# Meta keys join the other keys' columns in the prompt attention of tiles 1 to 7

## The reference, cut to what the change touches

One step of a streaming encoder layer: RWKV-7 time mixing and multi-head latent attention run side by side on a prompt of 1024 tokens, with 16 meta tokens in front, and on a decoding batch; an MLP follows. The prompt's attention lets each block of 128 queries see the meta keys and all keys of its own and earlier chunks.

## Time and profile before

| what | value |
|---|---|
| median of 3 runs | 1978.33 us (1974.82 to 1984.16) |
| the profiled execution's own time | 1968.48 us |
| its span in the trace | 1966.7 us |
| TensorE busy (share of the span) | 1822.9 us (93%) |
| VectorE busy | 944.6 us (48%) |
| ScalarE busy | 674.8 us (34%) |
| GpSimd busy | 339.6 us (17%) |
| mean granted TensorE clock | 0.961 of full speed |
| tiles 1 to 8 of the prompt phase in the span | about 369 to 920 us |

### The profile page before, as it was taken

One profiled execution on the slowest core, in us unless ns is written; L12 is line 12 of the kernel. 1 busy time (PEld: TensorE's weight loads), 2 busy tenths in 40 slices (PEclk: granted clock), 3 DMA queues, 4 the chain that ended last, 5 costly groups with the idle time before them and its releaser, 6 DMA issues. The chain is left out here.

```text
span 1966.7 us, 39859 instructions
## 1 busy us (share of the span) xinstructions
PE 1822.9 (93%) x16777; PEld 1558.3 (79%) x16777; DVE 944.6 (48%) x1827; ACT 674.8 (34%) x1351; POOL 339.6 (17%) x328
## 2 busy tenths in 40 slices
PE   6999996899889988988779999999999999999997
PEld 5999993576667666666668889999999999999996
DVE  7610125657776666664243654333553333643335
ACT  2221212344454454543222133333433333433331
POOL 0000003333223213121100413111023111131110
PEclk9999995899999999997789999999999999999998
DMA  5552220111011011011426134444344444344441
GB/s 187 184 190 97 74 95 13 50 47 61 22 62 61 16 47 60 16 47 36 123 85 249 65 97 128 128 128 128 110 138 148 128 128 128 118 146 134 126 127 64
DMA packets 168837, 196.32 MB, mean 100 GB/s; under 512 B 19714, under 2 KB 143258, under 8 KB 167668
## 3 DMA queue, kind: packets, MB, share of 16 engines
q1 hardware_dynamic: 166500, 186.35, 30.6%
q0 software_dynamic: 2192, 7.93, 1.0%
HBM read 165.82 MB, written 29.25 MB: 99 GB/s over the span
## 5 line engine op out<-in xcount | busy, mean ns | idle before, releaser
L766 DVE TENSOR_TENSOR c_wo_lo<-c_raw,c_wo_hi 128x1024 fp32r<-128x1024 f32 x94 | 115.2, 1225 | 454.8 <-ACT c_wo_hi L693 454.7
L912 PE MATMUL c_pY<-c_wo_hi,c_hl 128*128 128x512 f32 x564 | 221.3, 392 | 0.0
L912 PE MATMUL c_pY<-c_wo_lo,c_hh 128*128 128x512 f32 x564 | 221.1, 392 | 0.0
L912 PE MATMUL c_pY<-c_wo_hi,c_hh 128*128 128x512 f32 x564 | 220.4, 391 | 0.0
L693 ACT ACTIVATE c_wo_hi<-c_raw 128x1024 fp32r<-128x1024 f32 x94 | 99.7, 1061 | 325.3 <-PE c_pY L912 325.3
L653 POOL TENSOR_TENSOR c_hid<-c_relu 128x384 f32<-128x384 f32 x96 | 79.3, 826 | 669.7 <-ACT c_relu L708 669.7
L944 PE MATMUL c_pU<-c_zT_hi,c_wo_hi 128*128 128x384 f32 x768 | 151.3, 338 | 1.7 <-DVE c_zT_lo L761 1.6
L944 PE MATMUL c_pU<-c_zT_lo,c_wo_hi 128*128 128x384 f32 x768 | 148.6, 334 | 0.0
L944 PE MATMUL c_pU<-c_zT_hi,c_wo_lo 128*128 128x384 f32 x768 | 148.5, 334 | 0.0
L944 PEld LDWEIGHTS c_pU<-c_zT_hi,c_wo_hi 128*128 128x128 f32 x768 | 137.7, 188 | 10.2 <-DVE c_zT_lo L761 2.7
L944 PEld LDWEIGHTS c_pU<-c_zT_hi,c_wo_lo 128*128 128x128 f32 x768 | 134.5, 188 | 0.0
(11 more groups left out here) (458 smaller groups left out, 3326.8 us busy)
## 6 DMA issues: line engine op xcount, KB each, us to landing
c_raw<-w_down SPq DMA_DIRECT2D x96, 512.0 KB, 3.5
c_raw<-w_up SPq DMA_DIRECT2D x96, 512.0 KB, 4.7
scratch_p<-a_o SPq DMA_DIRECT2D x72, 154.0 KB, 1.8
m_pr<-w_in SPq DMA_DIRECT2D x8, 1232.0 KB, 7.2
m_pr<-scratch_p SPq DMA_DIRECT2D x8, 1232.0 KB, 5.3
m_prev<-scratch_p SPq DMA_DIRECT2D x7, 896.0 KB, 4.5
scratch_h<-m_ring POOLq DMA_DIRECT2D x9, 512.0 KB, 3.0
scratch_mix<-m_ring SPq DMA_DIRECT2D x9, 512.0 KB, 2.7
```

What stands on the lines that cost most here:

```text
L766: dve.tensor_tensor(row_lo[slot_of(U)], row_raw[U % 2][:, :], row_hi[slot_of(U)].bitcast(F32), ALU.subtract).then_inc(S("row_lo"), 1)
L912: last = pe.matmul(pY[2 * t + half][:, :], x, w[:, 512 * half:512 * half + 512], start=first and a == 0, stop=final and a == 2, skip_group ...
```

```diff
+        def folded(i):
+            return META + P * i <= SEQ
+        def first_key(i):
+            return 0 if folded(i) else META
+        def wide(i):
+            return META - first_key(i) + P * i
...
 # TensorE, step "score", v == 0
-                        bank = J.fill(pe, (i, "sm"))
-                        for h in range(HEADS):
-                            last = pe.matmul(bank[0:n, META * h:META * h + META], qT[0:QH, h, 0:n], kTall[0:QH, h, 0:META],
-                                             start=True, stop=True)
-                        J.filled(last)
+                        if not folded(i):
+                            bank = J.fill(pe, (i, "sm"))
+                            for h in range(HEADS):
+                                last = pe.matmul(bank[0:n, META * h:META * h + META], qT[0:QH, h, 0:n], kTall[0:QH, h, 0:META],
+                                                 start=True, stop=True)
+                            J.filled(last)
...
-                    for k0 in range(0, P * i, 512):
-                        k1 = min(k0 + 512, P * i)
-                        last = pe.matmul(SC[:, k0:k1], qT[:, v, :], kTall[:, v, META + k0:META + k1],
+                    for k0 in range(0, wide(i), 512):
+                        k1 = min(k0 + 512, wide(i))
+                        last = pe.matmul(SC[:, k0:k1], qT[:, v, :], kTall[:, v, first_key(i) + k0:first_key(i) + k1],
                                          start=True, stop=True)
...
 # TensorE, step "weights"
-                        turns(("PT", v, j), lambda b: [(b[:, P * x:P * x + P], Pb[v % 2][:, P * (t - 1):P * t])
+                        skip = META - first_key(i)
+                        turns(("PT", v, j), lambda b: [(b[:, P * x:P * x + P], Pb[v % 2][:, skip + P * (t - 1):skip + P * t])
                                                        for x, t in enumerate(group)])
...
 # GpSimd, step "turn"
                         pool.wait_ge(S("scored"), HEADS * (i - 1))
+                        pool.wait_ge(S("expm_done"), HEADS * (i - 1))
...
+                if s == "weights" and folded(i):
+                    pool.wait_ge(S("exp_done"), HEADS * (i - 1) + v + 1)
+                    if v == 0 and i >= 2:
+                        J.wait_filled(pool, (i - 1, "pmT"))
+                    pool.tensor_copy(pm[:, v, :], Pb[v % 2][:, 0:META]).then_inc(S("expm_done"), 1)
...
 # ScalarE, step "score"
-                if s == "score" and v == 0:
+                if s == "score" and v == 0 and not folded(i):
...
-                    act.activation(Pb[v % 2][:, 0:P * i], SC[:, 0:P * i], ACT.Exp, scale=SCALE, bias=nb[:, v:v + 1],
+                    if m >= 2:
+                        act.wait_ge(S("expm_done"), m - 1)
+                    act.activation(Pb[v % 2][:, 0:wide(i)], SC[:, 0:wide(i)], ACT.Exp, scale=SCALE, bias=nb[:, v:v + 1],
                                    accum_out=rs[:, v:v + 1]).then_inc(S("exp_done"), 1)
-                    act.activation(pm[:, v, :], sm[:, v, :], ACT.Exp, scale=SCALE, bias=nb[:, v:v + 1],
-                                   accum_out=rsm[:, v:v + 1]).then_inc(S("expm_done"), 1)
+                    if not folded(i):
+                        act.activation(pm[:, v, :], sm[:, v, :], ACT.Exp, scale=SCALE, bias=nb[:, v:v + 1],
+                                       accum_out=rsm[:, v:v + 1]).then_inc(S("expm_done"), 1)
...
 # VectorE, steps "score" and "merge_turn"
-                    if v == 0:
+                    if v == 0 and not folded(i):
                         J.wait_taken(dve, (i, "sm"))
                         step(dve.tensor_reduce(mm[:, :], sm[:, :, :], X, ALU.max))
                     dve.wait_ge(S("scored"), m + 1)
-                    step(dve.tensor_reduce(mxc[:, v:v + 1], SC[:, 0:P * i], X, ALU.max))
...
+                    step(dve.tensor_reduce(mxc[:, v:v + 1], SC[:, 0:wide(i)], X, ALU.max))
+                    if folded(i):
+                        dve.tensor_scalar(nb[:, v:v + 1], mxc[:, v:v + 1], -SCALE, None, ALU.mult).then_inc(S("nb_ready"), 1)
...
+                    if folded(i):
+                        dve.wait_ge(S("exp_done"), HEADS * i)
+                        dve.reciprocal(den[:, :], rs[:, :]).then_inc(S("den_ready"), 1)
+                        dve.wait_ge(S("den_ready"), i)
```

More of the change, by code:

```diff
@@ L2037, in _ @@
                     dve.wait_ge(S("scored"), m + 1)
-                    step(dve.tensor_reduce(mxc[:, v:v + 1], SC[:, 0:P * i], X, ALU.max))
-                    dve.tensor_scalar(nb[:, v:v + 1], mxc[:, v:v + 1], mm[:, v:v + 1], -SCALE, ALU.max, ALU.mult)\
-                       .then_inc(S("nb_ready"), 1)
-                if s == "merge_turn":
[L2042 to L2045, removed]
+                    step(dve.tensor_reduce(mxc[:, v:v + 1], SC[:, 0:wide(i)], X, ALU.max))
+                    if folded(i):
+                        dve.tensor_scalar(nb[:, v:v + 1], mxc[:, v:v + 1], -SCALE, None, ALU.mult).then_inc(S("nb_ready"), 1)
+                    else:
+                        dve.tensor_scalar(nb[:, v:v + 1], mxc[:, v:v + 1], mm[:, v:v + 1], -SCALE, ALU.max, ALU.mult)\
+                           .then_inc(S("nb_ready"), 1)
+                if s == "merge_turn":
+                    if folded(i):
+                        dve.wait_ge(S("exp_done"), HEADS * i)
+                        dve.reciprocal(den[:, :], rs[:, :]).then_inc(S("den_ready"), 1)
+                        dve.wait_ge(S("den_ready"), i)
+                    else:
+                        dve.wait_ge(S("expm_done"), HEADS * i)
+                        dve.tensor_tensor(den[:, :], rs[:, :], rsm[:, :], ALU.add).then_inc(S("den_ready"), 1)
+                        dve.wait_ge(S("den_ready"), i)
+                        step(dve.reciprocal(den[:, :], den[:, :]))
                     bank = J.take(dve, (i, "OT"))
```

## The result

| | before | after |
|---|---|---|
| median | 1974.82 us (13 runs, 1970.63 to 1992.91) | 1988.92 us (13 runs, 1981.09 to 2001.43) |
| ratio after / before | | 1.0067, 95% interval 1.0038 to 1.0096 |
| profiled execution, its span | 1968.48 us, 1966.7 us | 1988.92 us, 1986.4 us |

The changed kernel is slower by 0.67%, about 13 us, give or take 6. The two profiled executions lie 20 us apart, since the one of before is among its faster runs; what follows uses their traces for the mechanism and the ratios for its size.

A forecast was written before the change was run, and what follows sets the result against it. TensorE, in order and about nine tenths busy over the eight prompt tiles, was taken to set the end. Savings of 12 us against 15 us of stalls (5 and 10) gave +3 us: 1981 us, range 1967 to 1995.

The forecast's parts named there:

- "same": Whole kernel: a change within the noise of the median; chance 0.47, against faster 0.2 and slower 0.33.
- TensorE's saving: Head of tiles 1 to 7: dropping eight two-pass meta-key products, less the wider rows' cost, saves about 9 us net.
- ScalarE's credit: ScalarE loses 0.29 us and a sum read-out per head; mostly this fills idle time, credited 3 us.
- The stall at head 2: Tiles 1 to 7: head 2's exponential waits for head 0's copy behind GpSimd's multiply; 15 us, 5 left after absorption.
- later waits absorb 10 of them: Later waits, such as TensorE's 5.1 us for rotary key columns, absorb much of head 2's 15 us, leaving 5.
- The stall at the tile's end: Tiles 2 to 7: transpose of the meta weights waits for head 7's copy behind the query rotation; 10 us.
- The way in which the forecast said it could end slower: Head 2's stalls are not absorbed, because ScalarE's later copies for TensorE queue behind the stalled exponential: 1993 us.
- the case without any stall: The stalls of the waiting copies vanish in slack: 1968 us.

## Why the prediction came out on the right side but too small

The changed kernel took 1.0067 of the time before, about +13 us, where 1.0015 (+3 us) was forecast as the likeliest and "same" was given the largest chance; the measured interval, 1.0038 to 1.0096, lies wholly above 1. The main cause: GpSimd works in order, and its copy of head 0's meta weights, for which head 2's exponential waits, was placed behind a 4 us multiply. In tiles 1 to 4 this leaves TensorE idle for 3.1 to 4.2 us, once a tile, and its granted clock right after each of these gaps was 0.50, half speed. With that one copy moved ahead of the multiply, and nothing else changed, the kernel took 0.9988 of the time before instead of 1.0067: this order is worth 0.79%, about 15.6 us (give or take 7), as much as the whole loss.

- **TensorE's saving was sized well.** The forecast took 9 us from TensorE's work for the eight separate products of two passes, less what the wider rows give back. With the two copies that others wait for (head 0's and head 7's) moved earlier in GpSimd's order, TensorE's busy time in tiles 1 to 7 was 423.1 us against 431.1 before, 8.0 us less at the same mean clock of 0.98, against 9 forecast. (Some records of products can be missing from a trace, so the count of instructions is not exact.)
- **ScalarE's credit did not show.** The forecast credited 3 us for the dropped exponentials and sum read-outs. ScalarE's busy time in the stage fell from 225.8 to 209.2 us in that run, but TensorE's waits rose from 44.3 to 48.0 us. So whatever ScalarE freed did not shorten what TensorE waits for, taken together. Joining the meta columns to the others (the fold) with these two copies moved gained 0.32% (ratio 0.9968, interval 0.994 to 0.9995), about 6 us where the forecast had 12; the interval reaches from 1 to 12 us.
- **The stall at head 2 is the term that was mis-sized: 5 us foreseen, 15.6 us measured.** Before absorption it was foreseen well: TensorE's waits for an exponential grew from 8.4 to 23.7 us, 15.3 us, where 15 were worked out from the start times. The forecast let later waits absorb 10 of them. Against the kernel with head 0's copy alone moved, whose waits for an exponential were 9.3 us, the changed kernel waits 14.4 us more there but 8.3 us more in all, so about 6 were absorbed. What was not in the sum is what TensorE does after such a gap. Its 32 Newton products took 1.98 us after 3.08 us of idle time, against 1.15 us in the kernel before, where the gap was 0.77 us; the granted clock was 0.50 and 1.00. With head 0's copy moved, TensorE's busy time in the stage was 422.2 us, without the move 433.1: 10.9 us from slower products, beside the 8.3 us of waits. (These are single profiled executions, and their sum of 19.2 us is somewhat above the 15.6 us of the ratios.)
- **Not all of the slow stretch sits right behind the stall.** Of 53 slices of 1 us with a granted clock under 0.9 in the changed kernel, 23 lie elsewhere in the tiles. One such stretch, from 414.4 to 421.7 us, had a granted clock of 0.53, though the longest wait of TensorE in the 20 us before it was 0.80 us; with both copies moved the same products ran at 1.00. The slow clock goes away with the stalls, but why it fell in those places no run shows.
- **The trace before already bore this.** In its tile 1 TensorE waited 2.53 us for the normed latents (m_c), the granted clock of the next 3.6 us was 0.55, and 32 Newton products took 1.71 us instead of 1.15 (timeline of TensorE, then the stretch, columns as before):

```profile
386.58 0.69 PE L1367 MATMUL b_R<-m_const,m_c 128*128 128x128 f32 x2 [2.53 <-DVE m_c L1904]
...
388.60 1.71 PE L1346 MATMUL b_R<-b_IA,b_XA 64*64 64x64 f32 x32
```

```profile
386.58:390.20 3.62, 3.62 (x39) 2.54 (x39) 0.89 (x3) 2.52 (x7) 0.00 (x0) 0.55 0.15 43
```

A forecast that turns work into waits had to price slower products after a wait of this length too.

- **The stall at the tile's end was probably oversized: 10 us foreseen, about 2 and 4 us measured.** TensorE did wait 7.3 us for head 7's copy, which stands behind the query rotation. But moving that copy alone took the ratio only from 1.0067 to 1.0059, and moving it when the other was already early from 0.9988 to 0.9968; neither step is larger than its uncertainty of about 7 us. The forecast counted each wait in full; with the first copy already early, the waits summed to 52.8 us with the last copy late and 48.0 with it early, and the stage to 475.6 and 471.5 us.

So -12 +5 +10 = +3 us became about -6 +16 +3 = +13 us. That the measured time still lies in the stated range of 1967 to 1995 us is partly luck: the saving was 6 us too large and the first stall 11 us too small, and the 7 us too much for the second stall took part of that back. The way in which the forecast said it could end slower, that the stalls are not absorbed (1993 us), is close to the outcome, but mostly for another reason: about 6 of the 10 us were absorbed, and the slower clock cost more than that. (By its own terms that case adds up to 1991 us, and the case without any stall to 1966, not the 1993 and 1968 us written.)

A measurement that bears on it from the other side: the copies and both waits put into the kernel before, without the fold, made it 1.0149 of its time. The copies and their stalls cost some 29 us there, and the fold recovers about half of that.

The Trainium skill, in "TensorE: Matmul & The Clock Gate", section "What's actually happening", says that "the default state is throttled, and activity releases the throttle", with levels of 1.2 and 2.4 GHz. The traces agree after the stalls of tiles 1 to 4: with a granted clock of 0.50, the lower of the two levels, 32 products took 1.97 to 1.98 us against 1.15. Where the clock fell without a long gap, no run shows whether this rule is the reason. In "Perfetto Trace Analysis", section "Tensor Engine Instruction (MATMUL, LD_WEIGHTS)", the Trainium skill says that "ACT/DVE/GPSIMD are strict FIFO". The trace agrees here too: in tile 4 both waiting copies ran only when the multiply had ended at 587.70 us, though their data had been ready at 576.44 and 579.95.

What stays open: what the last copy's place costs (2 to 4 us, no more than its uncertainty), why the clock also fell away from the stalls, and why the fold recovers about 16 us in a kernel with the stalls and saves about 6 us in one without. Each ratio is uncertain by about 0.3%, so the two may be the same number.

## What to carry to other kernels

Before giving an idle engine a small task that others wait for, look at what stands ahead of it in that engine's order: the 0.2 us copy left TensorE idle for 3 to 4 us because a 4 us multiply came first. In tile 4 the copy's data were ready 7 us before that multiply began, while GpSimd sat idle waiting for VectorE, so there was room for the copy ahead of it. A gap of 3 to 4 us on TensorE is to be priced as the gap and a slower stretch after it; here, for the first copy, the second part was as large as the first (10.9 us beside 8.3). Where a change both saves and stalls, reorder the stall away before judging the saving: here it turned 1.0067 into 0.9968.

## What the runs showed of the hardware

- After 3.08 us without work, TensorE's granted clock was 0.50, 32 products of 64x64 took 1.98 us instead of 1.15, and four transposes 1.11 instead of 0.65.
- The length of the gap alone did not tell what followed. In the changed kernel the granted clock was 0.52 after the 1.92 us gap of tile 6, but 1.00 after the 2.24 us gap of tile 5 and the 1.60 us gap of tile 7.
- A GpSimd copy of 128x16 took 0.20 us (median of 56, 0.19 to 0.69), less than ScalarE's exponential of that size (0.29 us, with a sum read-out of 0.19 us behind it).
- Sixteen more columns cost ScalarE's exponential 0.01 us (0.70 us for 528 columns, 0.69 for 512).
